# A bound on the row number in the experts' gathers and scatter-adds

## What was changed

Both indirect DMAs get a bound (the last real row) and are told that a row number beyond it is no error. The gather takes its row numbers from the table's second column, as the scatter-add does; there a free slot of partition p has the number 2,048 + p (p + 1 in the second half), and the bound is 2,047. The spare rows are no longer filled from a tile, and the counts of the waits on it are one transfer lower.

```diff
@@ SyncE @@
                 sp.dma_start(y_d[t * P:(t + 1) * P, :], x1[t]).then_inc(x1_out, 16)
-                if t == 0:
-                    sp.dma_start(y_d[S:S + P, :], x1[t]).then_inc(x1_out, 16)
...
-            sp.wait_ge(x1_out, 16 * (TT + 1))
+            sp.wait_ge(x1_out, 16 * TT)
@@ GpSimd (the same wait twice more) @@
             def gather(b, q):
-                pool.tensor_copy(idx_g[q], table[:, ds(b, 1), 0]).then_inc(idxg_ok, 1)
+                pool.tensor_copy(idx_g[q], table[:, ds(b, 1), 1]).then_inc(idxg_ok, 1)
                 pool.wait_ge(idxg_ok, b + 1)
                 pool.sem_inc(stand, 1)
-                pool.indirect_dma_start(xg[q], None, h2_q, bass.IndirectOffsetOnAxis(idx_g[q], 0)).then_inc(xg_in[q], 16)
+                pool.indirect_dma_start(xg[q], None, h2_q, bass.IndirectOffsetOnAxis(idx_g[q], 0), bounds_check=S * NT - 1, oob_is_err=False).then_inc(xg_in[q], 16)
...
-                        pool.indirect_dma_start(y_q, bass.IndirectOffsetOnAxis(idx_s[q][:, 0:1], 0), ye[z], None, compute_op=ALU.add).then_inc(y_out[z], 16)
+                        pool.indirect_dma_start(y_q, bass.IndirectOffsetOnAxis(idx_s[q][:, 0:1], 0), ye[z], None, bounds_check=S * NT - 1, oob_is_err=False, compute_op=ALU.add).then_inc(y_out[z], 16)
```

More of the change, by code:

```diff
@@ L690, in _ @@
             pool.wait_ge(sq2_ok, TT)
-            pool.wait_ge(x1_out, 16 * (TT + 1))
+            pool.wait_ge(x1_out, 16 * TT)
             chain.up(pool.memset(strict, 1.0))
```

## What the kernel has to compute

```python
flat_e = eid.reshape(-1)                     # two experts for each token
order = jnp.argsort(flat_e)
...
padded = (counts + EXPERT_BLOCK - 1) // EXPERT_BLOCK * EXPERT_BLOCK
...
tok_buf = jnp.zeros((P,), jnp.int32).at[dest].set(stok)
w_buf = jnp.zeros((P,), jnp.float32).at[dest].set(sw)
...
def expert_block(args):
    e, toks = args
    xb = xt[toks]
    hid = jax.nn.silu(xb @ w_e_gate[e]) * (xb @ w_e_up[e])
    return hid @ w_e_down[e]
...
contrib = (y_buf.reshape(P, D) * w_buf[:, None]).astype(xt.dtype)
y = jnp.zeros_like(xt).at[tok_buf].add(contrib)
```

## The kernel as it stood

| what | value |
|---|---|
| median of 3 runs | 1776.12 us (1775.21 to 1777.55) |
| profiled execution, its own time | 1780.75 us |
| its span | 1778.9 us |
| TensorE busy | 1636.0 us (92%) |
| GpSimd busy | 191.1 us (11%) |
| scatter-adds (L743) | 51, 1,594 ns each on GpSimd |
| gathers (L712) | 55, 1,007 ns each on GpSimd |
| granted TensorE clock, mean | 0.967 |
| DMA share, 1300 to 1400 us / 1400 to 1500 us | 1.00 / 0.49 |
| TensorE busy in the same | 100.00 us / 94.82 us |

### One profiled run, no edit

The page is one execution under the profiler, slowest core; times in us unless marked ns, Lnnn a source line. Parts: engine busy times, 40 slices in busy tenths (PEclk is TensorE's granted clock), DMA queues, the critical chain, the costliest instruction groups (busy, mean ns, idle before and its releaser), DMA issues.

```text
span 1778.9 us, 23621 instructions
## 1 busy us (share of the span) xinstructions
PE 1636.0 (92%) x8184; PEld 905.5 (51%) x8185; DVE 1030.0 (58%) x2049; ACT 554.8 (31%) x1108; POOL 191.1 (11%) x371
## 2 busy tenths in 40 slices
PE   6998899999999898999999994899999989999892
PEld 3653456564644555888888883333333333333330
DVE  6675687887887676688888656223333323332323
ACT  4214554454543667223233221111111111111112
POOL 0110000000000000000000001122222222222221
PEclk9999999999999999999999996899999999999996
DMA  9551201010000120243444627899899657999997
GB/s 360 213 179 60 72 25 36 25 48 1 1 1 1 60 57 17 71 106 94 131 106 133 214 83 308 341 368 396 303 355 403 201 166 260 392 398 369 401 397 251
DMA packets 129021, 329.26 MB, mean 185 GB/s; under 512 B 10432, under 2 KB 71912, under 8 KB 104368
## 3 DMA queue, kind: packets, MB, share of 16 engines
q1 hardware_dynamic: 117200, 300.46, 45.3%
q0 software_dynamic: 11744, 27.79, 6.4%
HBM read 301.72 MB, written 26.51 MB: 185 GB/s over the span
## 4 chain that ended last, share of the span: by engine, by line
PE 85%; ACT 4%; DVE 4%; DMA 3%; issue 3%; SPq 0%; POOLq 0%; POOL 0%; ACTq 0%; DVEq 0%
PE ps L1372 20%; PE ps L1390 10%; PE ps L1274 7%; PE ps L1276 7%; PE ps L1275 7%; PE ps L1167 5%; PE ps L1217 4%; PE ps L1192 4%; PE ps L1173 3%; PE ps L1087 3%; PE ps L1231 3%; PE ps L1203 2%; PE ps L1125 2%; PE ps L1366 2%; ACT arena L856 2%
## 5 line engine op out<-in xcount | busy, mean ns | idle before, releaser
L1372 PE MATMUL ps<-arena 128*64 128x512 f32 x1632 | 380.2, 609 | 21.3 <-issue 15.1
L1993 DVE COPY arena<-ps 128x256 f32<-128x256 f32 x51 | 21.6, 424 | 391.0 <-ACT arena L1003 391.0
L1372 PEld LDWEIGHTS ps<-arena 128*64 128x64 f32 x1632 | 115.6, 140 | 239.3 <-issue 226.5
L1274 PE MATMUL ps<-rounded 128*128 128x512 f32 x512 | 200.5, 392 | 2.4 <-DVEq L1796 2.4
L1276 PE MATMUL ps<-rounded 128*128 128x512 f32 x512 | 200.0, 391 | 0.0
L1275 PE MATMUL ps<-rounded 128*128 128x512 f32 x512 | 199.8, 390 | 0.0
L1390 PE MATMUL ps<-arena 128*64 128x512 f32 x816 | 186.3, 598 | 0.6 <-DVE arena L2015 0.6
L1611 DVE TENSOR_SCALAR_CACHE_REDUCE arena<-arena,small 128x384 bf16<-128x384 f32 (+2 forms) x192 | 171.1, 939 | 0.0
L743 POOL DMA_INDIRECT sum_rows<-arena,ones x51 | 81.4, 1596 | 442.1 <-DVE arena L2015 431.2
L1007 ACT ACTIVATE arena<-ps 128x256 f32<-128x256 f32 x51 | 19.6, 384 | 344.4 <-PE ps L1381 344.4
L1217 PE MATMUL ps<-arena 128*64 128x128 f32 x1152 | 97.4, 289 | 24.5 <-ACT arena L856 21.8
(11 more groups left out here) (303 smaller groups left out, 2183.8 us busy)
## 6 DMA issues: line engine op xcount, KB each, us to landing
arena<-in_w_e_up_dram SPq DMA_DIRECT2D x64, 1024.0 KB, 18.4
arena<-in_w_e_gate_dram SPq DMA_DIRECT2D x64, 1024.0 KB, 16.1
arena<-in_w_e_down_dram SPq DMA_DIRECT2D x32, 2048.0 KB, 15.2
arena<-in_w_mod_dram SPq DMA_DIRECT2D x12, 2048.0 KB, 9.3
arena<-in_w_in_dram SPq DMA_DIRECT2D x48, 512.0 KB, 4.7
arena<-in_x_dram SPq DMA_DIRECT2D x16, 512.0 KB, 6.9
sum_rows<-arena SPq DMA_DIRECT2D x9, 512.0 KB, 2.6
arena<-cum_rows SPq DMA_DIRECT2D x8, 512.0 KB, 5.3
```

Of the source, the lines that this page charges most:

```text
L1274: pe.matmul(out, w_h, a_h, start=first, stop=False)
L1372: m = pe.matmul(ps[o * TB:(o + 1) * TB, 2, 0:2 * FQ].rearrange("p (j n) -> p j n", j=2), xT[:, k % NX, k // NX * TB:(k // NX + 1) * TB], w ...
```

## Measured

Run time stayed within half a per cent, down by 0.45%.

The kernel after takes 1770.28 us (median of 8, 1766.55 to 1773.29), the kernel before 1777.46 us beside it (median of 8, 1775.21 to 1782.59). The ratio is 0.9955, 95% interval 0.9942 to 0.9969: 8.0 us faster, between 5.5 and 10.3 us. The profiled execution itself took 1770.52 us, its span is 1768.8 us. The profiled execution of the kernel before took 1780.75 us (span 1778.9 us), 3.3 us above its median, so the two traces lie further apart than the medians do.

A forecast was written before the change was run, and what follows sets the result against it. The prediction took TensorE to bound the experts' loop (1140 to 1745 us), with DMA engines nearly full of weights beside it. Its terms, -2 -3.5 -2 -0.5 +1 = -7 us, gave 1769 us, range 1760 to 1778.

The forecast's parts named there:

- The wait at 1152 us: TensorE's wait at 1151.92 us, behind six gathers and two scatters in a full stretch, should lose about 2 us.
- The 5.2 us gap at 1442 us: TensorE's wait behind a long run of one expert hardly changes; only one or two experts' weights stand before it.
- The wait near 1724 us: TensorE's wait ending 225 us of full queues, where about 15 us of transfers vanish: most of 3.7 us goes (-3.5 us).
- The two waits on the up weights: TensorE's waits in the experts' loop put down to the up weights, 4.6 us, lose about 2 us.
- The ends: At the loop's two ends, the first gather and last two scatter-adds on the chain together lose 0.5 us.
- GpSimd's extra work: A bound may lengthen GpSimd's work per indirect DMA; hidden inside blocks except at the loop's ends: +1 us.
- The strongest other side: Bound doubles GpSimd's instruction (1.6 to 3.2 us), skipped rows still take queue time: ends add 4 us, 1780 us; slower 0.10.

## Looking back

### Why the prediction was right in its total and wrong in some of its steps

The time was forecast at 1769 us, 7 us faster; it came out at 1770.28 us, 7.2 us less by medians and 8.0 us by the ratio (5.5 to 10.3 us). The main cause was named rightly: 37% of the rows moved belonged to free slots, and without them the experts' weights land sooner where TensorE waits for them. The median landing of the up weights fell from 18.4 to 16.5 us, TensorE's late waits (those from 1660 us on, in one profiled execution of each kernel) from 8.29 to 4.16 us, and one lowered clock (1.70 us) went with the longest wait. The rest came at the end of the kernel, where the last two scatter-adds landed sooner (1.74 us). That the rows moved are the cause, and not reads of one and the same row, is shown by two runs: with free slots reading different rows and all bytes kept, the time did not move (ratio 1.0002, 0.999 to 1.0015); with nearly all rows skipped, every late wait was gone and the kernel was 12.8 us faster than before. The Trainium skill, DMA: Bandwidth & Descriptors, section Queues, rings and completion order, says that each DMA engine takes turns between its queues packet by packet. The landing times fit: with the payload of the gathers and scatter-adds all but gone the up weights landed in 12.5 us. No run here shows the turns themselves, nor separates the time of the DMA engines from the bytes moved.

Step by step:

- **The wait at 1152 us, read as a wait on weights (forecast -2 us): wrong.** The 15.1 us of waits that no event explains (0.88, 4.26, 1.14, 5.18 and 3.68 us) were taken to be most likely waits on weights. Only the 3.68 us near 1724 us was one: the sequencer's register loads ended at 1723.1 us, 5.0 us ahead of the product, and with nearly no rows moved the gap was gone. The gap at 1152 us went from 4.26 to 4.21 us, and was 4.17 us with nearly no rows moved (4.40 and 5.15 us with the bound on the gather or the scatter-add alone). TensorE's sequencer shows what fills it: one compare-and-branch over the body of the run loop (L1424), met for the first time in this copy of the expert's code, stood there for 5.29 us, and one 16 KB instruction transfer started at 1151.87 us; then come register loads. Of what the 5.29 us consist stays open: the experts' weights kept the queues full there in every run (a DMA share of 1.02 or 1.03 from 1144 to 1156 us). The view of that source line in the kernel before (operation, count, duration in ns, min/median/max):

```profile
L1424 PEldq COMPARE_BRANCH  x1: 5286/5286/5286, 1149.0 to 1149.0; - x1
```

- **The 1.14 us gap near 1184 us (not in the sum).** The same line stands before it, met for the first time in another copy of the expert's code. The branch took 2.12 us before, 1.82 us after and 0.90 us with nearly no rows, and the gap 1.14 us, 0.81 us and nothing. So a wait of this kind can shrink with the rows moved, here by 0.33 us.
- **The 5.2 us gap at 1442 us (forecast: hardly changes): right, for another reason.** It was put down to a burst of weights. It is the loop over an expert's further blocks (L1425, L1426), which has 13 rounds whatever the expert needs; this one needed 4, and TensorE's sequencer walked 9 empty rounds of 0.73 us each, two branches in every round. The view of these source lines in the kernel before, 1400 to 1500 us:

```profile
L1425 PEldq COMPARE_BRANCH  x13: 86/218/225, 1403.3 to 1445.2; - x13
```

```profile
L1426 PEldq COMPARE_BRANCH  x12: 73/214/216, 1403.7 to 1444.8; - x12
```

  The Trainium skill, Advanced Engine Details and Errata, section Control Flow Timing, gives about 108 ns for a compare-and-branch; these took 214 to 218 ns at the median, and the measurement decides.
- **The wait near 1724 us (forecast -3.5 us): right in size, in two parts.** The waits there went from 3.68 to 1.48 + 0.85 us, so 1.35 us; the other 1.70 us are the 16 products that no longer run at a granted clock of 0.69. Together 3.05 us. The clock was not in the forecast, so that the size fits is luck.
- **The two waits on the up weights (forecast -2 us): nearly right.** 4.61 to 1.83 us, so 2.8 us.
- **The ends (forecast -0.5 us): too small.** The transfer of the first gather lost 0.25 us. From the last products to the load of the sums 1.74 us went, because two scatter-adds in series both landed sooner (5.0 and 4.7 us before, 3.6 and 3.7 us after) and GpSimd's own instructions became the limit; with the bound on the scatter-add alone this stretch was 9.86 us, and with nearly no rows 9.81 us, against 9.80 us after: the same floor.
- **GpSimd's extra work (forecast +1 us): did not come.** The bound costs 67 ns on a gather and 3 ns on a scatter-add.
- **The strongest other side** (GpSimd's instruction doubles and skipped rows still take queue time, 1780 us) did not occur in either half: the queue's time fell by 35% and the instruction stayed.

The forecast counted 2 us at 1152 us that did not come. Against that, it counted 1.5 us too little at the ends, 0.8 us too little on the up weights, and 1 us of extra work by GpSimd that did not come. These misses nearly cancelled, so that the total is this close is luck in part. Most of the 38 us of DMA time that went (17.5% less 11.4% of 628 us) bought nothing, since from 1200 to 1400 us TensorE was busy 200.00 us of 200 both before and after, with the queues at 0.98 and 0.91.

The store of the spare rows was not tried by itself. Nothing in the traces gives it a share, though none is ruled out: SyncE issues the first weights behind the stores at 1079.09 us before and 1079.03 us after.

### What to carry to other kernels

Before crediting saved bytes to an idle gap, find what ends the gap: a wait marked "issue" may be a sequencer that walks empty loop rounds or meets a branch over a loop body for the first time, and the two long ones here (5.18 and 4.26 us) gained nothing from the rows that went. Where weights stream at full queues, padding rows in gathers and scatter-adds are worth skipping, but only the stretch in which TensorE already waits pays back, here 8 us for 38 us of DMA time. A wait that is cut short can pay twice, when the clock behind it stays up.

### What the runs showed of the hardware

- Skipped rows still leave packets, but these take next to no time: with nearly all rows skipped the software queue had 11,120 packets and a 1.0% share.
- Here a scatter-add's rows held the queues longer than a gather's. Bounding the gather took 5.4 MB and 2.2 points off the software queue's share, bounding the scatter-add 5.0 MB and 3.8 points.
- A gap of 3.68 us on TensorE was followed by 5.5 us at a mean granted clock of 0.69, between the full 2.4 GHz and the lower level of 1.2 GHz, while gaps of 1.48 us and less in the kernel after were followed by 1.00. A gap of 3.15 us before was followed by 16 products in 3.65 us, as at 1.00, and one of 3.31 us, with the bound on the scatter-add alone, by 16 in 5.15 us. These are single executions.
- Most of an indirect transfer's time to landing was not its payload. Beside the experts' weights, a gather with nearly no rows still lands in 6.5 us at the median (8.6 us with all its rows), a scatter-add in 7.8 us (9.0 us).
- In the kernel before, TensorE's sequencer took the branch over the run loop's body (L1424) in 2.16, 5.29 and 2.12 us the first time in three copies of the code (1136, 1149 and 1180 us), and in 0.20 us the next time, at 1193 us. In a fourth copy, that of the first expert, it took 0.22 us at 1123 us.
